# Layer normalization after a depthwise convolution: sums about a pivot, shared between GpSimd and TensorE

### Which function is being tuned?

```python
def conv_module(u, state, w_in, b_in, w_dw, b_dw, ln_g, ln_b, w_out, b_out):
    a = u @ w_in + b_in
    glu = a[..., :D_MODEL] * jax.nn.sigmoid(a[..., D_MODEL:])
    xin = jnp.concatenate([state.astype(glu.dtype), glu], axis=1)
    y = lax.conv_general_dilated(xin, w_dw[:, None, :], window_strides=(1,), padding='VALID',
                                 dimension_numbers=('NWC', 'WIO', 'NWC'),
                                 feature_group_count=D_MODEL) + b_dw
    yf = y.astype(jnp.float32)
    mu = jnp.mean(yf, axis=-1, keepdims=True)
    var = jnp.mean(jnp.square(yf - mu), axis=-1, keepdims=True)
    yn = (yf - mu) * lax.rsqrt(var + EPS) * ln_g.astype(jnp.float32) + ln_b.astype(jnp.float32)
    z = jax.nn.silu(yn).astype(u.dtype) @ w_out + b_out
    return z, xin[:, -(CONV_WIDTH - 1):]
```

### What was edited?

VectorE, ScalarE, TensorE and GpSimd all get a different program for this normalization. The mean of chunks 0 and 1 over the channels serves as a pivot. GpSimd adds those two chunks, TensorE sums the tile with ones ahead of the blocks of u = 4, and ScalarE copies the scaled sum to `PIV`. GpSimd then subtracts the pivot from each finished chunk (0 to 6) in place, squares the result, and adds deviations into `SDEV` and squares into `SSQ`, while the other engines go on with later chunks. VectorE subtracts the pivot from the last chunk before its tap banks are added. At the end TensorE sums `SSQ`, `SDEV`, the last chunk and its square (made by ScalarE) with ones. ScalarE makes the mean and its square, VectorE forms the variance as the mean of squares less the square of the mean, and ScalarE takes Ln and Exp. The remaining mean is subtracted from chunks 0 and 1 by VectorE and from chunks 2 to 7 by GpSimd. GpSimd's DMA issues for the convolution states (`conv_states`) come behind this work in its program.

```diff
+        (PIV, SDEV), e = over(z_at, ("pivot", [P, T], F32), ("dev_sum", [P, T], F32))
+        SSQ, TSQ = CST[:, C_COS:C_COS + T], CST[:, C_SIN:C_SIN + T]
...
+        U_PIVOT, N_OWN = 4, 2
...
+            def ones(banks, src, first, last):
+                for h, cc in enumerate(HALVES):
+                    m = pe.matmul(PS[:, banks + h, 0:HT], ONE, src[:, cc], start=first, stop=last)
+                return m
+
             for u in range(1, NC):
+                if u == U_PIVOT:
+                    pe.wait_ge(S["ld_const"], 16)
+                    pe.wait_ge(S["ln_pool"], 1)
+                    pe.wait_ge(blk_free, B_CONV + 2 * u)
+                    ones(2, TSQ, True, True).then_inc(S["ln_sums"], 1)
                 for mb in range(2):
+                    if u == U_PIVOT and mb == 1:
+                        pe.wait_ge(S["ln_act"], 1)
                     glu_block(u, mb)
                 taps_pe(pe, u - 1)
             taps_pe(pe, NC - 1)
...
-            pe.wait_ge(S["ld_const"], 16)
-            pe.wait_ge(S["conv_done"], NC - 1)
             pe.wait_ge(S["tap_used"], NC)
-            means(0, NC - 1)
-            pe.wait_ge(S["conv_done"], NC)
+            pe.wait_ge(S["ln_pool"], 2)
+            ones(4, SSQ, True, False)
+            states_out(0)
+            pe.wait_ge(S["ln_dve"], NC)
+            ones(0, SDEV, True, False)
             pe.wait_ge(S["tap_used"], NC + 1)
-            means(NC - 1, NC).then_inc(S["stat_ready"], 1)
-            states_out(0)
-            for c in range(NC):
-                pe.wait_ge(S["dev_ready"], c + 1)
-                pe_ones(pe, TMP[c % 2], c == 0, c == NC - 1).then_inc(S["dev_used"], 1)
+            ones(0, F[:, NC - 1, :], False, True).then_inc(S["ln_sums"], 1)
+            pe.wait_ge(S["ln_act"], 2)
+            ones(4, TMP[0], False, True).then_inc(S["ln_sums"], NC - 2)
             pe.wait_ge(S["cs_rows"], 2)
             states_out(1)
 
+            pe.wait_ge(S["ln_act"], NC)
+            pe.wait_ge(S["stat_used"], 2)
             pe_linear(pe, S_CONVO, B_CONVO, 8 * 1, last=(0, 0, 2))
...
                 diags_act(act, u - 1, 0, N_DG)
+                if u == U_PIVOT:
+                    act.wait_ge(S["ln_sums"], 1)
+                    act.activation(two(PIV[:, :]), PS[:, 2:4, 0:HT], ACT.Copy, scale=1.0 / (2 * P)).then_inc(S["ln_act"], 1)
                 glu(u)
...
             act.preload_act_table_set(LOG_EXP)
-            for c in range(NC):
-                act.wait_ge(S["mean_ready"], 1 + c)
-                if c >= 2:
-                    act.wait_ge(S["dev_used"], c - 1)
-                L(act.activation(TMP[c % 2][:, :], F[:, c, :], ACT.Square), S["dev_ready"], wait=False)
             state_rows(0)
-            act.wait_ge(S["dev_used"], NC)
-            rstd_act(act, L, 2)
+            act.wait_ge(S["tap_used"], NC + 1)
+            act.activation(TMP[0][:, :], F[:, NC - 1, :], ACT.Square).then_inc(S["ln_act"], 1)
+            act.wait_ge(S["ln_sums"], 2)
+            act.activation(two(QV[:, :]), PS[:, 0:2, 0:HT], ACT.Square, scale=1.0 / D).then_inc(S["ln_act"], 1)
+            act.activation(two(TMP[3][:, :]), PS[:, 0:2, 0:HT], ACT.Copy, scale=1.0 / D).then_inc(S["ln_act"], NC - 3)
+            act.wait_ge(S["stat_used"], 2)
+            L(act.activation(TMP[2][:, :], TMP[2][:, :], ACT.Ln, bias=EPS_COL))
+            L(act.activation(RS[:, :], TMP[2][:, :], ACT.Exp, scale=-0.5), S["std_ready"], wait=False)
...
-            for k in range(TURNS):
+            last = F[:, NC - 1, :]
+            dve.wait_ge(S["ln_act"], 1)
+            dve.wait_ge(S["conv_done"], NC)
+            L.need(done[NC - 1])
+            L(dve.tensor_tensor(last, last, PIV[:, :], ALU.subtract), wait=False)
+            done[NC - 1] = L.last()
+            add_pe(NC - 1, 0)
+            L.need(done[NC - 1])
+            dve.tensor_tensor(last[:, 0:SEQ], last[:, 0:SEQ], PS[:, tap_bank(NC - 1, 1), :], ALU.add).then_inc(S["ln_dve"], NC)
+            dve.wait_ge(S["ln_dve"], NC)
+            for k in range(2, TURNS):
                 add_pe(NC - 1, k)
-            dve.wait_ge(S["stat_ready"], 1)
-            L(dve.tensor_scalar(two(TMP[3][:, :]), STAT, 1.0 / D, None, ALU.mult), S["stat_used"])
-            for c in range(NC):
-                L(dve.tensor_tensor(F[:, c, :], F[:, c, :], TMP[3][:, :], ALU.subtract), S["mean_ready"], wait=False)
+            dve.wait_ge(S["ln_sums"], NC)
+            dve.wait_ge(S["ln_act"], 3)
+            dve.scalar_tensor_tensor(two(TMP[2][:, :]), STAT, 1.0 / D, two(QV[:, :]), ALU.mult, ALU.subtract).then_inc(S["stat_used"], 2)
+            dve.wait_ge(S["ln_act"], NC)
+            for c in range(N_OWN):
+                L(dve.tensor_tensor(F[:, c, :], F[:, c, :], TMP[3][:, :], ALU.subtract), wait=c == N_OWN - 1)
             rstd_dve(dve, 1)
             for c in range(NC + 1):
...
                 if c < NC:
+                    if c >= N_OWN:
+                        dve.wait_ge(S["ln_pool"], 3 + c - N_OWN)
                     L(dve.tensor_tensor(TMP[c % 2][:, :], F[:, c, :], RS[:, :], ALU.mult), S["silu_ready"], wait=False)
...
+            def conv_chunk(c):
+                pool.wait_ge(S["conv_done"], c + 1)
+                pool.wait_ge(S["tap_used"], c + 2)
+
+            def deviation(c):
+                L(pool.tensor_tensor(F[:, c, :], F[:, c, :], PIV[:, :], ALU.subtract))
+
+            def square(dst, c):
+                return L(pool.tensor_tensor(dst, F[:, c, :], F[:, c, :], ALU.mult))
+
+            conv_chunk(1)
+            L(pool.tensor_tensor(TSQ, F[:, 0, :], F[:, 1, :], ALU.add), S["ln_pool"])
+            pool.wait_ge(S["ln_act"], 1)
+            deviation(0)
+            square(SSQ, 0)
+            deviation(1)
+            square(TSQ, 1)
+            L(pool.tensor_tensor(SDEV[:, :], F[:, 0, :], F[:, 1, :], ALU.add))
+            L(pool.tensor_tensor(SSQ, SSQ, TSQ, ALU.add))
+            for c in range(2, NC - 1):
+                conv_chunk(c)
+                deviation(c)
+                square(TSQ, c)
+                L(pool.tensor_tensor(SDEV[:, :], SDEV[:, :], F[:, c, :], ALU.add))
+                L(pool.tensor_tensor(SSQ, SSQ, TSQ, ALU.add), S["ln_pool"] if c == NC - 2 else None)
+            pool.wait_ge(S["ln_act"], NC)
+            for c in range(N_OWN, NC):
+                L(pool.tensor_tensor(F[:, c, :], F[:, c, :], TMP[3][:, :], ALU.subtract), S["ln_pool"], wait=False)
             pool.wait_ge(S["tap_full"], NC)
             conv_states(pool)
```

More of the change, by code:

```diff
@@ L266, in trunk @@
         assert e <= p_at + 8704
+        (PIV, SDEV), e = over(z_at, ("pivot", [P, T], F32), ("dev_sum", [P, T], F32))
+        assert e <= top[0], (e, top[0])
+        SSQ, TSQ = CST[:, C_COS:C_COS + T], CST[:, C_SIN:C_SIN + T]
         QA, QB = [None] * 3, [None] * 3
@@ L328, in trunk @@
         ld_stg = [sem(f"ld_pairs{b}") for b in range(DB)]
-        S["dev_used"], S["dev_ready"], S["mean_ready"], S["silu_ready"] = S["g_full"], S["g_hi"], S["g_lo"], S["g_dve"]
+        S["ln_sums"], S["ln_act"], S["ln_dve"], S["silu_ready"] = S["g_full"], S["g_hi"], S["g_lo"], S["g_dve"]
+        S["ln_pool"] = S["stat_ready"]
         S["st_full"] = S["g_s1"]
@@ L2722, in states_out @@
                     m.then_inc(S["bank_full"], 1)
[L2724 to L2728, removed]
-            pe.wait_ge(S["ld_const"], 16)
-            pe.wait_ge(S["conv_done"], NC - 1)
-            pe.wait_ge(S["tap_used"], NC)
-            means(0, NC - 1)
-            pe.wait_ge(S["conv_done"], NC)
-            pe.wait_ge(S["tap_used"], NC + 1)
-            means(NC - 1, NC).then_inc(S["stat_ready"], 1)
-            states_out(0)
-            for c in range(NC):
-                pe.wait_ge(S["dev_ready"], c + 1)
-                pe_ones(pe, TMP[c % 2], c == 0, c == NC - 1).then_inc(S["dev_used"], 1)
+            pe.wait_ge(S["tap_used"], NC)
+            pe.wait_ge(S["ln_pool"], 2)
[3 more added lines that the diff above has]
+            ones(0, SDEV, True, False)
+            pe.wait_ge(S["tap_used"], NC + 1)
+            ones(0, F[:, NC - 1, :], False, True).then_inc(S["ln_sums"], 1)
+            pe.wait_ge(S["ln_act"], 2)
+            ones(4, TMP[0], False, True).then_inc(S["ln_sums"], NC - 2)
             pe.wait_ge(S["cs_rows"], 2)
             states_out(1)
+            pe.wait_ge(S["ln_act"], NC)
+            pe.wait_ge(S["stat_used"], 2)
             pe_linear(pe, S_CONVO, B_CONVO, 8 * 1, last=(0, 0, 2))
@@ L3044, in _ @@
                 pool.dma_start(VROW[row:row + n, :], a[src].rearrange("l (c p) -> (l c) p", p=P)).then_inc(S["ld_vec"], 16)
+            pool.wait_ge(S["ld_const"], 16)
+            def conv_chunk(c):
[23 more added lines that the diff above has]
+                L(pool.tensor_tensor(F[:, c, :], F[:, c, :], TMP[3][:, :], ALU.subtract), S["ln_pool"], wait=False)
             pool.wait_ge(S["tap_full"], NC)
```

### Where does the old version spend its time?

One profiled execution on the slowest core, in us unless ns is written; L12 is line 12 of the kernel. 1 busy time (PEld: TensorE's weight loads), 2 busy tenths in 40 slices (PEclk: granted clock), 3 DMA queues, 4 the chain that ended last, 5 costly groups with the idle time before them and its releaser, 6 DMA issues.

```text
span 1623.5 us, 31423 instructions
## 1 busy us (share of the span) xinstructions
PE 1563.8 (96%) x13464; PEld 1435.5 (88%) x13464; DVE 945.9 (58%) x1229; ACT 739.4 (46%) x1289; POOL 186.8 (12%) x194
## 2 busy tenths in 40 slices
PE   8999799999999999999999879999999999999998
PEld 7788598999999999999889545566999999999998
DVE  6998547666483746633343475663376755647472
ACT  5434565436162544432333357674454352616342
POOL 1000000002020110010240352210000020202000
PEclk9999999999999999999999889999999999999999
DMA  7543143222223151321246300001213232222321
GB/s 204 147 118 100 38 157 110 97 82 96 78 92 117 64 167 64 104 86 53 71 124 216 117 1 1 1 1 65 92 59 100 77 122 87 99 72 94 116 78 56
DMA packets 139768, 146.97 MB, mean 91 GB/s; under 512 B 6578, under 2 KB 131330, under 8 KB 139295
## 3 DMA queue, kind: packets, MB, share of 16 engines
q1 hardware_dynamic: 138351, 138.23, 27.1%
q0 software_dynamic: 1280, 6.75, 1.3%
HBM read 132.08 MB, written 10.87 MB: 88 GB/s over the span
## 4 chain that ended last, share of the span: by engine, by line
PE 84%; DVE 7%; ACT 4%; issue 2%; SPq 1%; DMA 1%; ACTq 0%; DVEq 0%
PE ps L413 46%; PE ps L806 5%; PE ps L805 5%; PE ps L804 5%; PE ps L546 2%; PE ps L1647 2%; PE ps L2174 2%; PE ps L2152 2%; PE ps L1484 1%; PE ps L1485 1%; PE ps L1486 1%; DVE w_lo L398 1%; PE ps L2153 1%; PE ps L599 1%; PE ps L2095 1%
## 5 line engine op out<-in xcount | busy, mean ns | idle before, releaser
L413 PE MATMUL ps<-hid_hi,w_hi 128*128 128x272 f32 x1280 | 268.8, 289 | 2.2 <-DVE hid_lo L2475 1.5
L413 PE MATMUL ps<-hid_hi,w_lo 128*128 128x272 f32 x1280 | 267.5, 288 | 0.0
L413 PE MATMUL ps<-hid_lo,w_hi 128*128 128x272 f32 x1280 | 266.6, 288 | 0.0
L398 DVE TENSOR_TENSOR w_lo<-w_raw,w_hi 128x2048 fp32r<-128x2048 f32 x71 | 165.0, 2324 | 121.7 <-ACT w_hi L393 119.8
L393 ACT ACTIVATE w_hi<-w_raw 128x2048 fp32r<-128x2048 f32 x71 | 135.4, 1907 | 174.8 <-PE ps L413 171.7
L413 PE MATMUL ps<-x_hi,w_hi 128*128 128x272 f32 x896 | 202.1, 292 | 11.5 <-DVE x_lo L3023 4.3
L413 PEld LDWEIGHTS ps<-hid_hi,w_hi 128*128 128x128 f32 x1280 | 202.0, 188 | 3.9 <-issue 2.3
L413 PEld LDWEIGHTS ps<-hid_lo,w_hi 128*128 128x128 f32 x1280 | 202.1, 188 | 0.0
L413 PEld LDWEIGHTS ps<-hid_hi,w_lo 128*128 128x128 f32 x1280 | 200.9, 189 | 0.0
L413 PE MATMUL ps<-x_hi,w_lo 128*128 128x272 f32 x896 | 199.1, 289 | 0.0
L413 PE MATMUL ps<-x_lo,w_hi 128*128 128x272 f32 x896 | 198.7, 289 | 0.0
(11 more groups left out here) (445 smaller groups left out, 3216.6 us busy)
## 6 DMA issues: line engine op xcount, KB each, us to landing
w_raw<-in_ffn_w_out SPq DMA_DIRECT2D x64, 512.0 KB, 4.4
w_raw<-in_ffn_w_in SPq DMA_DIRECT2D x58, 512.0 KB, 4.3
w_raw<-in_nsa_w_in SPq DMA_DIRECT2D x20, 512.0 KB, 4.6
w_raw<-in_ple_w_gate SPq DMA_DIRECT2D x16, 512.0 KB, 3.9
w_raw<-in_conv_w_in SPq DMA_DIRECT2D x15, 512.0 KB, 5.3
w_raw<-in_conv_w_out SPq DMA_DIRECT2D x8, 512.0 KB, 4.2
w_raw<-in_nsa_w_o SPq DMA_DIRECT2D x8, 512.0 KB, 4.6
conv_in_turned<-conv_in SPq DMA_DIRECT2D x16, 203.2 KB, 3.0
```

Of the source, the lines that this page charges most:

```text
L398: dve.tensor_tensor(WL[par][:, :], RAW[par][:, :], WH[par][:, :].bitcast(F32), ALU.subtract)\
L413: m = pe.matmul(o_, w[par][:, wcols:wcols + P], x[:, k, c_], start=f, stop=l)
```

### What were the times without the change?

| | before |
|---|---|
| median of 3 runs | 1625.35 us |
| lowest and highest | 1621.46 and 1627.71 us |
| span of the profiled execution | 1623.5 us |
| TensorE matmuls busy | 1563.8 us (96%) |
| VectorE busy | 945.9 us (58%) |
| ScalarE busy | 739.4 us (46%) |
| GpSimd busy | 186.8 us (12%) |

### What happened to the run time?

The edit hardly moved the run time (+0.34%).

The changed kernel is slower: 1629.78 us median (1628.12 to 1632.22, 11 runs) against 1624.62 us (1621.10 to 1627.71, 11 runs) for the kernel before, a ratio of 1.0034 with a 95% interval of 1.0024 to 1.0045. The profiled spans are 1627.8 and 1623.5 us. GpSimd's busy time went from 186.8 to 239.6 us, VectorE's from 945.9 to 970.8 us.

What follows compares the result with a forecast made beforehand. The prediction took a serial chain after the last taps, where TensorE has run out of matrix work, to set the end: 12.2 us gained less 1.0 for the pivot's sum, 11.2 us, so 1614.5 us, between 1609 and 1621.

Steps and rivals of the forecast that it cites:

- eight summed tiles become four, and Silu comes 12.2 us sooner: After the last taps: four tiles instead of eight left to sum, so Silu near 185.7 instead of 197.88, 12.2 us sooner.
- the pivot's sum costs about 1 us: Ahead of the blocks of chunk 4, where TensorE is full, the pivot's sum adds 0.95 us of TensorE work.
- GpSimd keeps up: At the loop's end: GpSimd's four operations on chunk 6, possible from 169.4, end near 175.6, ahead of the taps' end at 177.
- the six subtractions of the mean behind the taps are harmless: Behind the taps: GpSimd's six subtractions, 1.46 us each, outpace the later chunks' demand, about 1.5 us apart, starting 5 us later.
- The other side: Five loop turns: SBUF contention, VectorE some 3 us late each, 15 lost against 11 gained, 1631 us; slower overall had 0.04.
- a mean of 1.46 us for one operation of 128 x 544: GpSimd's cost per tile operation, used for its loop work and its six mean subtractions: 1.46 us each.

### Why was the prediction wrong?

The prediction was 1614.5 us (1609 to 1621), 11 us faster; the kernel took 1629.78 us, 5 us slower (ratio 1.0034, 1.0024 to 1.0045).

**The step that failed.** The sum was 12.2 us gained by a shorter way from the last tap to the activation, less 1.0 us for the pivot's sum. It had no term for what GpSimd's new work does to VectorE. With nearly all of that work left out, the new order and the pivot kept, the kernel took 1610.5 us; with it, 1629.8 us.

**The main cause: VectorE and GpSimd exclude each other while both read SBUF.** A VectorE operation with two SBUF inputs that meets a GpSimd operation that reads SBUF waits for it: in the trace a product of 32 columns went from 0.21 to 1.36 us, one convolution tap from 0.75 us to as much as 1.84 us. A turn of the loop over the chunks, 18.0 us, had 1.9 us of idle time on VectorE, and this took more, some 4 us. TensorE then waited for VectorE's additions to free its tap banks. Shown three ways. In the kernel before, GpSimd operations with the same pattern of reads on tiles that nobody uses raised the time from 1625.5 to 1634.0 us (ratio 1.0056, 1.0037 to 1.0074). The same moments filled with memsets left it at 1625.7 us. And the changed kernel without GpSimd's deviations, squares and sums in the loop fell from 1629.8 to 1616.0 us.

The Trainium skill, page "SBUF — State Buffer", section "Who interferes with whom", states: "A DVE instruction with two SBUF inputs contends with a GpSimd instruction that reads SBUF", and not with one that only writes it. The traces agree on both halves: nine taps took 6.05 us alone, 6.04 us beside memsets, and 8.23 us where two reading operations met them. They agree with its limits as well: additions with one input in PSUM kept 0.69 us and a reduction its 1.19 us beside GpSimd. The same section counts tensor_scalar, when its operands meet certain conditions, among the operations that can contend through both ports; here it went from 0.55 to 0.96 us beside memsets. Casts of 128 x 128, which have one input too, went from 0.22 to 0.66 us beside memsets and to 1.37 us beside GpSimd's reads.

**That eight summed tiles become four, and Silu comes 12.2 us sooner: right.** In the changed kernel without GpSimd's work in the loop and behind the taps, TensorE's way from the last tap to the projection was 11.2 us, against 23.4 us in the kernel before (176.95 to 200.31): 12.2 us. That kernel took 1610.5 us (ratio 0.9921, 0.9892 to 0.9950), some 13 us less than the kernel before; in its profiled execution 1.6 us of that is luck and not the structure's, as the last taps had a granted clock of 1.00 where the kernel before had 0.81; they had 1.00 as well in the kernel before with only memsets added. The structure was worth what it was said to be; the price of having GpSimd fill it was left out.

**That the pivot's sum costs about 1 us: right in size.** TensorE spent 1.15 us on it.

**That GpSimd keeps up, since its chunk-6 work ends near 175.6: wrong.** GpSimd's four operations took 6.4 us where 6.2 had been allowed, but they started at 180.8 instead of 169.4, as VectorE had fallen behind, and TensorE waited 4.1 us for the result. The rate was nearly right and the start wrong. The late start comes from the contention: with GpSimd's reads added to the kernel before, where nobody waits for them, VectorE reached the same point at 182.6 us.

**That the six subtractions of the mean behind the taps are harmless, as they are faster than the chunks are asked for: wrong.** They came in time, but they read SBUF beside VectorE on the very chain that ends last. Two subtractions and two products on VectorE took 3.3 and 3.5 us instead of 1.35 us for each pair, and TensorE's wait for the first finished chunk was 8.7 us instead of 5.2. What this is worth in the kernel's time is less sure: with these subtractions alone left out the ratio to the kernel before was 1.0019 (1.0005 to 1.0033), which overlaps the changed kernel's.

**The other side was named and weighed too low.** The prediction named this contention as the strongest way to a loss: VectorE some 3 us behind in each of five turns, 1631 us in all. It gave slower 0.04 and within half a per cent 0.26; 1631 and the measured 1629.8 both lie within half a per cent of the kernel before, so the two chances do not say what was given to this rival, but it entered neither the sum nor the range. Measured, VectorE came to its last small operation of the loop 11.2 us late (180.6 instead of 169.4), near the 15 us of the rival, though TensorE's taps ended only 6.3 us late. (The sums are rounded: 1625.35 less 11.2 is 1614.2, and with 15 lost and 11 gained it is 1629.4.) The prediction read GpSimd's cost from a mean of 1.46 us for one operation of 128 x 544. The same trace had the sign in it: that operation took 1.35 us at least and 2.12 us at most, and the one at 372.06 us, of 2.11 us, began 0.9 us before the end of a VectorE operation with two SBUF inputs. The mean came from a stage where GpSimd is idle most of the time; in the loop VectorE is 90% busy, most of it with two-input operations.

**Where the time went, from the traces.** The taps end 6.3 us later: 5.3 us of waits of TensorE in front of three chunks' taps, 1.2 us of pivot and 1.5 us of taps that ran slower after the longest of these waits (granted clock 0.91 in that window), less 1.6 us that the kernel before lost in the last chunk's taps, where its clock was 0.81 and the changed kernel's 1.00. From the taps to the projection 23.4 us became 20.1: 12.2 gained by the new order, 4.1 given back by the wait for GpSimd, 3.5 by the stretched subtractions and products, and 1.5 by the sums that followed the wait (6.5 us instead of 4.9, granted clock 0.85 between 185 and 200). The projection so starts 3.1 us later, and another microsecond is lost while the rest of GpSimd's subtractions run.

### What carries over to other kernels?

GpSimd is no free helper beside a VectorE that is nearly full: before moving work to it, count the VectorE operations with two SBUF inputs that will run at the same time, and charge each meeting with about the time that the GpSimd operation takes alone, whatever VectorE's own length (here some 1.1 us for operations of 1.1 to 1.4 us). Work for GpSimd fits beside PSUM reads, reductions, or in VectorE's idle time. Writes such as memsets stretched only scalings and casts, and cost no time that could be measured here. To price it, add the same GpSimd operations on unused tiles to the kernel that you have; that takes one run and no new dependencies.

### What did the runs show of the hardware that was not expected?

- What a VectorE operation loses hardly depends on its own length: a product of 32 columns went from 0.21 to 1.36 us and a tap of 512 columns from 0.75 to 1.84 us, 1.1 us each. So the shortest operations lose the most for their length.
- Back-to-back operations of the two engines take turns; four GpSimd operations beside the gate and first taps added 4.1 us to VectorE's turn (from the gate's first product to the end of the nine taps 11.5 us instead of 7.4). GpSimd is held up as well: its first subtraction in the loop took 3.88 us against 1.36 us undisturbed.
- GpSimd's product of a tile with itself took 1.09 us where its operations on two different tiles took 1.33 us at best.
